# Rotary operands of 128 rows, and products that nobody reads, in a decoder trunk of two layers

**Profile.** One profiled execution on the slowest core, in us unless ns is written; L12 is line 12 of the kernel. 1 busy time (PEld: TensorE's weight loads), 2 busy tenths in 40 slices (PEclk: granted clock), 3 DMA queues, 4 the chain that ended last, 5 costly groups with the idle time before them and its releaser, 6 DMA issues.

```text
span 1363.4 us, 19869 instructions
## 1 busy us (share of the span) xinstructions
PE 1301.5 (95%) x6182; PEld 1052.1 (77%) x6182; DVE 1062.5 (78%) x1419; ACT 906.5 (66%) x1268; POOL 61.5 (5%) x94
## 2 busy tenths in 40 slices
PE   7999988999998899699999999999999999999996
PEld 7988867788887765478888888888888888888884
DVE  6975775655556243699899999999999998998998
ACT  5666853444442343187888878878878888888784
POOL 4000110000000000200000000000000000000000
PEclk9999999999999899799999999999999999999998
DMA  9642225565544231599999999999999999999992
GB/s 354 227 155 94 94 75 188 165 217 182 183 157 128 80 138 48 201 343 381 353 383 383 323 410 384 342 399 376 346 407 367 349 403 352 377 376 338 408 398 99
DMA packets 103726, 374.23 MB, mean 274 GB/s; under 512 B 12032, under 2 KB 12288, under 8 KB 103040
## 3 DMA queue, kind: packets, MB, share of 16 engines
q1 hardware_dynamic: 100512, 362.11, 71.3%
q0 software_dynamic: 3168, 11.54, 3.2%
HBM read 365.74 MB, written 7.86 MB: 274 GB/s over the span
## 4 chain that ended last, share of the span: by engine, by line
PE 87%; DVE 6%; ACT 3%; issue 2%; DMA 1%; POOL 1%; POOLq 0%; SPq 0%; ACTq 0%; DVEq 0%
PE ps L529 26%; PE ps L531 25%; PE ps L530 25%; PE ps L521 3%; PE ps L897 2%; PE ps L958 2%; DVE w_lo L1334 1%; ACT w_hi L1017 1%; ACT work L1074 1%; PE ps L865 1%; DMA raw<-w_xbc_dram 1%; PE ps L927 1%; POOL pow_out_t L460 0%; DVE bn L1495 0%; DVE h_lo L1519 0%
## 5 line engine op out<-in xcount | busy, mean ns | idle before, releaser
L1750 DVE TENSOR_TENSOR w_lo<-raw,w_hi 128x1024 fp32r<-128x1024 f32 x528 | 635.2, 1223 | 58.8 <-ACT w_hi L1264 46.2
L1264 ACT ACTIVATE w_hi<-raw 128x1024 fp32r<-128x1024 f32 x528 | 555.8, 1060 | 101.6 <-PE ps L531 97.6
L529 PE MATMUL ps<-w_hi,h_hi 128*128 128x512 f32 (+1 forms) x976 | 391.2, 401 | 8.2 <-DVE h_lo L1519 4.8
L531 PE MATMUL ps<-w_hi,h_lo 128*128 128x512 f32 (+1 forms) x976 | 381.0, 390 | 0.0
L530 PE MATMUL ps<-w_lo,h_hi 128*128 128x512 f32 (+1 forms) x976 | 379.4, 389 | 0.0
L529 PEld LDWEIGHTS ps<-w_hi,h_hi 128*128 128x128 f32 x976 | 183.7, 188 | 43.9 <-DVE h_lo L1519 4.2
L531 PEld LDWEIGHTS ps<-w_hi,h_lo 128*128 128x128 f32 x976 | 183.6, 188 | 39.7
L530 PEld LDWEIGHTS ps<-w_lo,h_hi 128*128 128x128 f32 x976 | 184.2, 189 | 35.1
L529 PE MATMUL ps<-w_hi,hid_hi 128*128 128x512 f32 x440 | 176.2, 400 | 3.2 <-DVE hid_lo L1544 1.5
L1017 ACT ACTIVATE w_hi<-raw 128x1024 fp32r<-128x1024 f32 (+1 forms) x134 | 138.1, 1044 | 61.5 <-PE ps L531 54.7
L530 PE MATMUL ps<-w_lo,hid_hi 128*128 128x512 f32 x440 | 174.7, 397 | 0.0
(11 more groups left out here) (288 smaller groups left out, 1199.8 us busy)
## 6 DMA issues: line engine op xcount, KB each, us to landing
raw<-w_moe_gu_dram SPq DMA_DIRECT2D x356, 512.0 KB, 5.6
raw<-w_moe_dn_dram SPq DMA_DIRECT2D x176, 512.0 KB, 5.8
raw<-w_ffn_gu_dram SPq DMA_DIRECT2D x44, 512.0 KB, 4.4
raw<-w_xbc_dram SPq DMA_DIRECT2D x24, 512.0 KB, 9.8
raw<-w_ffn_dn_dram SPq DMA_DIRECT2D x22, 512.0 KB, 4.6
raw<-w_z_dram SPq DMA_DIRECT2D x16, 512.0 KB, 4.3
raw<-w_out_dram SPq DMA_DIRECT2D x16, 512.0 KB, 3.4
ln_gb<-ln_gb_dram SPq DMA_DIRECT2D x4, 1024.0 KB, 8.0
```

Of the source, the lines that this page charges most:

```text
L529: mm(outp, a[0], b[0], start=first, stop=False)
L531: return mm(outp, a[1], b[0], start=False, stop=last)
L1264: A(w_hi[:, (S_MOE + r) % NPART, :], unit(R_MOE + r), ACT.Copy).then_inc(hi_done, 1)
L1750: TT(w_lo[:, (S_MOE + r) % NPART, :], unit(R_MOE + r), w_hi[:, (S_MOE + r) % NPART, :].bitcast(F32), ALU.subtract)\
```

**Starting point.**

| what | value |
|---|---|
| time, median of 3 runs (lowest to highest) | 1360.99 us (1360.52 to 1361.16) |
| the profiled execution's own time | 1365.18 us |
| its span | 1363.4 us |
| mean granted TensorE clock over the span | 0.985 of full |
| TensorE busy, share of the span | 95% |
| chain of waits: share of TensorE | 87% |
| first layer norm: idle before the transposes at 233.74 us | 2.53 us |
| product starts, 236.66 to 239.22 us, and from 239.89 us on | 0.43 us apart, then 0.23 us |
| granted clock, 460 to 465 and 465 to 470 us (latents) | 0.65, 0.67 |
| granted clock, 495 to 525 us (attention) | 1.00 |
| granted clock, 555 to 580 us (norm, router, gather), by 5 us | 0.71, 0.61, 0.73, 0.50, 0.74 |

**Computes.**

```python
h = layer_norm(DN_ALPHA * h + mix, ln_g, ln_b)
c_kv = rms_norm(c_kv, kv_norm_g);  q = rms_norm(x @ w_q_a, q_norm_g) @ w_q_b
k_nope, v = split(c_kv @ w_kv_b);  q_nope, q_rope = split(q)       # 128 and 64 per head
sc = (einsum("bqhd,bkhd->bhqk", q_nope, k_nope)
      + einsum("bqhr,bkr->bhqk", rope(q_rope), rope(k_rope))) * MLA_SCALE
pr = softmax(where(k_pos <= q_pos, sc, -inf));  o = einsum("bhqk,bkhd->bqhd", pr, v)
logits = x @ w_router + b_router;  top_val, top_idx = top_k(logits, 2)
out = sum(gates[e] * swiglu(x, w_gate[e], w_up[e], w_down[e]) for e in experts)
```

**Change tried.** The rotary rows of queries and keys get zeros in rows 64 to 127, written once by GpSimd after the first layer norm, and the rotary product of a score takes all 128 rows. In several places TensorE gets f32 products of two constant tiles over 256 columns, whose results nobody reads: 9 after the mixer's output product, 3 and 2 before the two tiles' latent transposes, 3 before the latent projections, 9 after the attention's output product, 5 before the ranks of the chosen experts and 3 before the gather.

```diff
-            with pool.Fori(0, NJ - NT) as j:
+            with pool.Fori(0, 2 * NG + NT) as j:
+                pool.wait_ge(pow_go, j + 1)
+                inverse_root(j)
+            pool.wait_ge(ln_done, 2 * NT)
+            g.memset(qr_T[ROPE:P, :, :], 0.0).then_inc(rope_pad, 1)
+            g.memset(kr_T[ROPE:P, :], 0.0).then_inc(rope_pad, 1)
+            pool.wait_ge(rope_pad, 2)
+            with pool.Fori(2 * NG + NT, NJ - NT) as j:
                 pool.wait_ge(pow_go, j + 1)
                 inverse_root(j)
...
+            def idle_products(bank, n):
+
+                for _ in range(n):
+                    mm(ps[:, bank, 0:2 * P], tri[:], causal_add[:], start=True, stop=True)
...
+            idle_products(4, 9)
             to_channel_major(0, 0)
...
             for t in range(NT):
+                idle_products(7, 3 - t)
                 pe.wait_ge(kq_done, t + 1)
...
+            idle_products(3, 3)
             pe.wait_ge(kqT_done, NT)
...
-                mm(ps[:, SCORE_BANKS[a % 4], 0:nk], qr_T[0:ROPE, h, tok(t)], kr_T[0:ROPE, 0:nk], start=False, stop=True)\
+                mm(ps[:, SCORE_BANKS[a % 4], 0:nk], qr_T[:, h, tok(t)], kr_T[:, 0:nk], start=False, stop=True)\
                     .then_inc(sc_mm, 1)
...
             pe.wait_ge(qrT_done, NT)
+            pe.wait_ge(rope_pad, 2)
             for a in range(4):
                 scores(a)
...
+            idle_products(3, 9)
             for t in range(NT):
                 to_channel_major(t, 2)
...
+            idle_products(6, 5)
             pe.wait_ge(chosen_done, 1)
...
+            idle_products(6, 3)
             gather(0)
```

**After the run.** About level: a run takes 0.42% less time than it did.

| | before | after |
|---|---|---|
| time, median of 10 runs (lowest to highest) | 1361.05 us (1360.27 to 1365.69) | 1357.11 us (1355.27 to 1358.49) |
| the profiled execution's own time | 1365.18 us | 1355.27 us |
| its span | 1363.4 us | 1353.5 us |
| its mean granted clock | 0.985 | 0.995 |

The ratio of after to before is 0.9958, 95% interval 0.9945 to 0.9972. The medians differ by 3.9 us, the ratio makes it 5.7 us, and its interval reaches from 3.8 to 7.5 us: faster by about 4 to 6 us. The two profiled executions differ by 9.9 us, more than the medians: that of before is one of its longest, that of after its shortest. The other nine of after report a mean granted clock of 0.989 to 0.993 instead of 0.995. What the two traces show is told first, and how much of it the other executions share is left to the experiments.

A forecast was written before the change was run, and what follows sets the result against it. TensorE was taken to set the pace while it has operands, running at half speed after waits for vector work. Attention 4, latents 2.5, router 4 and first norm 0.4 gave 11 us off 1361: 1350 us, 8 in 10 between 1345 and 1355.5.

The forecast's parts named there:

- the padding: Attention: 16 scores lose about 0.3 us each around the change of row count, 4.8 us; padding returns 4 us.
- the latents' start: Latent projections begin at half speed after gaps, 2.8 us lost; eight unread products fit the gaps and return 2.5 us.
- the router and gather: Gather's passes 6.48 us, 3.4 at full speed; transposes lost 0.9, router products 1.2; VectorE's tables limit part: 4 us won.
- the first norm: Nine products, 3.9 us against a 2.53 us gap, delay transposes about 1.3 us; full speed returns 1.7 us: net 0.4.
- the transposes ahead of it: Transposes before the router's products: lost 0.9 us to half speed, counted within the router's 4 us.
- the one that closed the sum: Whole kernel: 11 us off 1361, everything behind, TensorE-bound, moving forward, giving 1350 us.
- The strongest way to end slower: Speed falls anyway: unread products take 0.85 us each, overrun gaps by some 13 us, giving 1370 us; slower had chance 0.04.

**Why the time fell by 4 to 6 us and not by 11.**

The main cause of the measured outcome is the padding. A score was a product over 128 rows followed by one over 64, and each change of row count cost TensorE time: the second product started 0.53 us after the first, and the next one 0.63 us after it, where 0.43 us apart is the pace of equal products. With zeros up to 128 rows all three are 0.43 us apart, and the attention went from 27.26 to 22.69 us. With the zero rows alone the kernel took 1357.40 us against 1361.99 us, and the changed kernel, which has the unread products too, took 1357.11 us. The forecast had 4 us here, the trace shows 4.6 us, and this step held. The Trainium skill's page "TensorEngine Tiling (Array Packing)", section Key Properties, says that changing the tiling mode drains TensorE; the lost 0.1 and 0.2 us at the changes agree with that, though no run here shows that a product over 64 rows changes the mode, or separates a drain from another cause.

The forecast gave the unread products 7 us: 2.5 at the latents' start, 4 at the router and gather, 0.4 at the first norm. In the profiled execution the first two held as sums. The second head of the latents came 2.8 us sooner against the first product, and from the router's first product to the first expert's 15.09 us were needed instead of 19.17 us, 4.1 us less, the gather's passes 3.84 us instead of 6.48 us. Not each part of the router's sum held: the transposes ahead of it, forecast to regain 0.9 us, brought 0.1 us, since TensorE then stood 1.14 us instead of 0.56 us for VectorE's split of the transposed rows. In this execution every stretch behind the unread products ran at a granted clock of 1.00, where it had been 0.50 to 0.74. "TensorE: Matmul & The Clock Gate", a page of the Trainium skill, says in its Part 1 that the default state is the throttled one and that activity releases it; the trace agrees, 1.00 instead of 0.50 in the window of the gather.

At the first norm the step failed: instead of 0.4 us won, 0.5 us were lost. The nine products delayed the first transposes as forecast, and the products behind them ran at full speed, but most of that was lost in two waits that had not been there before: TensorE stood 0.42 us for VectorE's split of a weight and 0.32 us for its normalisation of the second tile.

The step that failed most is the one that closed the sum: 11 us off 1361 us, "with everything behind, TensorE-bound, moving forward". It was wrong twice.

First, the stretch behind did not just move. The first expert began 11.9 us earlier in the trace and the kernel ended 9.9 us earlier. The unread products shortened TensorE's part of the gather but not VectorE's tables, after which VectorE scaled the accumulator. So the accumulator's three writes were issued 0.9 us ahead of the first expert's first product instead of 3.1 us, and ScalarE stood 2.57 us for them instead of 0.17 us, ahead of splitting weights. The wait went with the gather in the other profiles, too: 0 to 0.22 us where the gather's passes took 6.2 to 6.6 us, 0.99 us where they took 5.21 us, 2.84 us in another execution with 3.84 us. With the accumulator scaled before the router's logits that wait vanished, the stretch from the first expert to the end took 782.83 us instead of 785.25 us, and the changed kernel 1354.65 us instead of 1357.11 us. The profile of before has this wait as 0.17 us: not idle time, but a transfer that had just come in time.

Second, the rows were those of an execution of 1365.18 us, and the sum was taken off a median of 1361 us. Off 1365.18 us, 11 us give 1354.2 us; the profiled execution of after took 1355.27 us. That this comes close is in part luck, as it was the shortest of the ten. Many executions of before take 4 us less than the profiled one, 8 of the 10 in the measured comparison and about half of all, and where they lose less to half speed, the unread products can win less. Alone, these products measured 1361.94 us against 1361.99 us, a ratio of 0.9989 (0.9972 to 1.0006), although the trace shows them 6.95 us ahead at the first expert. 2.3 us of that went behind it, where ScalarE's wait (2.84 us) and half speed (first products 9.67 us instead of 8.06 us) fell together; 0.7 us had been lost by the latents' first square (455.17 us instead of 454.50 us). The rest of the difference is not explained by a trace. With the accumulator written early and still no zero rows the kernel took 1359.04 us, on another chip. That the shorter executions of before run part of the filled stretches at full speed is only argued, from their reported mean clock of 0.986 to 0.988 against 0.981 to 0.985: all five profiled executions of before took 1364.5 to 1366.7 us, and none of the shorter ones has a trace.

The strongest way to end slower, that the speed falls all the same and the unread products overrun their gaps, did not occur: all of them ran at full speed in every profiled execution that had them. But half speed was not always kept away from what followed: in two of these four executions it came back at the first expert and cost 1.6 us of its first products. The forecast time of 1350 us was too low, and the median of 1357.11 us lies above its range of 1345 to 1355.5 us. The ratio of 0.9958 would put it at 1355.3 us, at the range's upper end, but that is no sign that the sum was right: about half of the forecast 11 us came.

**What to carry to other kernels.**

Where products over 64 rows alternate with products over 128 rows, zero rows that make them equal can pay: here they took GpSimd 2.1 us once, some 250 us ahead of their use, and saved 0.3 us for each score. When a stretch is to be made faster, look at every wait of nearly zero on the engines beside it (here ScalarE's 0.17 us for three writes): work of another engine that is just in time becomes the next limit, and issuing it earlier is part of the change. And before rows are summed, compare the profiled execution's own time with the median: what only a long execution loses, the others cannot win.

**What the runs showed of the hardware that was not expected.**

Half speed comes and goes between executions of one program. With the zero rows alone, the gather's 32 passes took 5.21 us in one profiled execution and 6.20 us in the other; all with unread products ahead took 3.84 us. The Trainium skill's page "TensorE: Matmul & The Clock Gate" says in its Part 1 that the number of slow products at a kernel's start varies from run to run; these numbers show the same in the middle of a kernel.

The same wait need not have the same effect. Ahead of the first expert TensorE stood 1.74 us both in the changed kernel and with the unread products alone; then the first ran on at a granted clock of 1.00 and the second at 0.82 over the first expert's first products.

The second norm, which got no unread products, was slow in the profile of before from 430 to 435 us (clock 0.66), in another of before and in that of after from 445 to 450 us (0.66 each), and in one execution with unread products elsewhere not at all, which was worth 1.5 us. So the place of its loss is not an effect of the change. At the latents' start of before TensorE had waited 1.61, 1.27 and 1.62 us, with 0.9 us of transposes between two waits, and then ran slow (clock 0.65 from 460 to 465 us): none of the waits just ahead of it was longer than 1.62 us.
